# Gathering one expert's tokens at a time, choosing for two streams together, and beginning hyena's output product earlier

## The edit

- The gather ahead of the loop is gone. Each pass of the loop ends with the gather of the next expert (`gather_rows`, `gather_turned` on TensorE, `take` on ScalarE): the rows are picked by one-hot products into a bank of the accumulator in four column groups, copied to SBUF, turned, and copied again. The first expert's gather stands ahead of the loop; the last expert stands behind it with no gather.
- The one-hot matrix is made for one expert at a time (`choose` on VectorE).
- The choice runs for both streams at once, on 64 partitions.
- The context stream's expert sum moves to another buffer, since the context rows stay in use.
- Of hyena's output product for the latent stream, the first six of eight blocks of channels are computed at two places inside the last chunk.

```diff
+            def hyena_out_early(j):
+                for q in range(2):
+                    read_out(pe, plan[f"hy_y{D // HC - 2}1"].tiles + q)
+                hyena_out(0, j, False, range(KB - 2))
...
                     hyena_filters(c, 1)
+                    if not more:
+                        hyena_out_early(0)
                     hyena_back(c, 0, 0)
                     hyena_into(c, 1)
                     if more:
                         hyena_project(c + 1, 1, 0)
+                    else:
+                        hyena_out_early(1)
                     hyena_back(c, 1, HY_SLOTS + 2 * int(more))
...
-                pe.wait_ge(choice_ready, layer + 1)
-                t = plan[f"gather{layer}"].tiles
-                for s in range(streams):
-                    for k in range(KB):
-                        o = open_tile(t)
-                        for j in range(NT):
-                            h = h_main[:, j, :] if streams == 2 and s == 0 else rows_h[:, NT * s + j, :]
-                            mm(o, paired(h, k), chosen[:, NT * s + j, :], j == 0, j == 1,
-                               tile_full[t % 4] if j else None)
-                        t += 1
+                def gather_rows(e):
+                    pe.wait_ge(choice_ready, base.experts + e + 1)
+                    if streams == 2:
+                        for j in range(NT):
+                            for half in range(2):
+                                for s in range(2):
+                                    g = 2 * half + s
+                                    h = h_main[:, j, :] if s == 0 else rows_h[:, NT + j, :]
+                                    mm(acc[32 * g:32 * g + 32, 0, :], chosen[:, NT * s + j, :],
+                                       h[:, half * 512:half * 512 + 512], j == 0, j == 1,
+                                       rows_gathered if j and g == 3 else None, tile_position=(0, 32 * g))
+                    else:
+                        for g in range(4):
+                            j, half = divmod(g, 2)
+                            mm(acc[32 * g:32 * g + 32, 0, :], chosen[:, j, :], h_main[:, j, half * 512:half * 512 + 512],
+                               True, True, rows_gathered if g == 3 else None, tile_position=(0, 32 * g))
+                def gather_turned(e):
+                    pe.wait_ge(gathered_ready, base.experts + e + 1)
+                    for v in range(4):
+                        o, part = acc[:, 1, v * 2 * m:(v + 1) * 2 * m], pair_cols(gathered, v // 2, v % 2)
+                        signal = gathered_turned if v == 3 else None
+                        if streams == 2:
+                            turn(o, part, signal)
+                        else:
+                            mm(o, part, const("lanes2")[:, 0:2 * m], True, True, signal)
...
+                    if not last:
+                        if streams == 2:
+                            pe.wait_ge(late_read, 4 * e + 6)
+                        gather_rows(e + 1)
+                        gather_turned(e + 1)
...
+                gather_rows(0)
+                gather_turned(0)
+                if streams == 2:
+                    pe.sem_inc(late_read, 4)
+                with pe.Fori(0, E_N - 1) as e:
+                    expert(e, False)
+                expert(E_N - 1, True)
...
+                def take(e):
+                    act.wait_ge(rows_gathered, base.experts + e + 1)
+                    nc.scalar.activation(gathered, acc[:, 0, :], ACT.Copy).then_inc(gathered_ready, 1)
+                    act.wait_ge(gathered_turned, base.experts + e + 1)
+                    nc.scalar.activation(taken[:, 0:KB * m].rearrange("p (h v c) -> p h v c", h=2, v=4),
+                                         acc[:, 1, 0:KB * m].rearrange("p (v h c) -> p h v c", h=2, v=4),
+                                         ACT.Copy).then_inc(taken_ready, 1)
...
-                for s in range(streams):
-                    mine = left[:, s * S:(s + 1) * S]
-                    for _ in range(CAP // 8):
-                        step(nc.vector.max(top8[:, :], mine))
...
+                mine = left[0:rows]
...
+                for _ in range(CAP // 8):
+                    step(nc.vector.max(top8[0:rows], mine))
...
+                def choose(e):
+                    nc.vector.tensor_tensor(chosen[:, 0:tiles, :], codes[:, 0:tiles, bass.ds(e, 1)].broadcast_to([P, tiles, CAP]),
+                                            const("iota").unsqueeze(1).broadcast_to([P, tiles, CAP]),
+                                            ALU.is_equal).then_inc(choice_ready, 1)
...
                     ins.then_inc(spread_ready, 1)
+                    if not last:
+                        dve.wait_ge(rows_gathered, base.experts + e + 1)
+                        choose(e + 1)
```

More of the change, by code:

```diff
@@ L372, in plan_moe @@
     plan.add(f"codes{layer}", tiles=1)
-    plan.add(f"gather{layer}", tiles=KB * streams)
     plan.add(f"experts{layer}", loads=MOE_LOADS * E_N, tiles=moe_body_tiles(streams) * E_N, experts=E_N)
@@ L491, in build_program @@
         sink_exp = sb("sink_exp", [P, 4])
-        gate = sb("gate", [P, 2 * NT, E_N])
+        gate = sb("gate", [P, 2 * NT, 32])
         codes = sb("codes", [P, 2 * NT, E_N])
-        top8 = sb("top8", [E_N, 8])
+        top8 = sb("top8", [64, 8])
         act_in = sb("act_in", [P, KB, 2])
@@ L563, in build_program @@
         spread_ready = sem("spread_ready")
+        rows_gathered = sem("rows_gathered")
+        gathered_ready = sem("gathered_ready")
+        gathered_turned = sem("gathered_turned")
         late_full = sem("late_full")
@@ L636, in build_program, with expert_sum @@
         sw_probs = rows_h[:, 3, :].rearrange("p (b c) -> p b c", b=2)
-        xe = [cols_x, scr(0, 4096).rearrange("p (k c) -> p k c", k=KB)]
-        chosen = scr(4096, 2048).rearrange("p (i c) -> p i c", i=2 * NT)
+        ctx_sum = scr(NT * D, NT * D).rearrange("p (j d) -> p j d", j=NT)
+        def expert_sum(i):
+            return rows_h[:, i, :] if i < NT else ctx_sum[:, i - NT, :]
         gate_part = scr(4096, 512)
@@ L642, in build_program @@
         down_part = scr(4608, 512)
+        gathered = scr(5632, 512)
         taken = scr(6144, 512)
@@ L647, in build_program @@
         spread_cols = scr(8192, 512).rearrange("p (i t) -> p i t", i=2 * NT)
[L648 to L652, removed]
+        chosen = scr(8704, 2 * NT * CAP).rearrange("p (i c) -> p i c", i=2 * NT)
+        aff = scratch[0:64, 6656:6912]
+        left = scratch[0:64, 7168:7424]
+        picked = scratch[0:64, 7680:7936]
+        count = scratch[0:64, 8192:8448]
+        zeros = scratch[0:64, 8960:9216]
         logit = scr(6144, 64).rearrange("p (i e) -> p i e", i=2 * NT)
@@ L857, in rows_out, with tile_to_acc @@
                     t += NT
-            def tile_to_acc(stage, n, x, j, last):
+            def tile_to_acc(stage, n, x, j, last, blocks=range(KB)):
                 if plan[stage].acc:
@@ L869, in tile_to_acc @@
                             kk = 4 * half + k
+                            if kk not in blocks:
+                                continue
                             fin = kk == KB - 1
@@ L1150, in hyena_back, with hyena_out @@
                     t += 1
+            def hyena_out(s, j, last, blocks=range(KB)):
+                tile_to_acc(f"hy_out{s}", plan["hy_out0"].loads, lambda k, j: hy_z[:, k, s * S + j * P:s * S + (j + 1) * P],
+                            j, last, blocks)
+            def hyena_out_early(j):
+                for q in range(2):
+                    read_out(pe, plan[f"hy_y{D // HC - 2}1"].tiles + q)
+                hyena_out(0, j, False, range(KB - 2))
             def hyena():
@@ L1179, in pair_cols @@
                 return part.rearrange("p (q c r) -> p q r c", r=2, c=P)[:, q, r, :]
-            def paired(rows, k):
-                return rows.rearrange("p (q c r) -> p q r c", r=2, c=P)[:, k // 2, k % 2, :]
             def experts(layer, during_choice=()):
@@ L1189, in experts @@
                 tiles = NT * streams
+                rows = 32 * streams
                 t = plan[f"logits{layer}"].tiles
@@ L1206, in experts @@
                 o = open_tile(t)
-                for i in range(tiles):
-                    turn(o[0:E_N, i * P:(i + 1) * P], gate[:, i, :], tile_full[t % 4] if i == tiles - 1 else None)
+                for j in range(NT):
+                    for s in range(streams):
+                        mm(o[32 * s:32 * s + 32, j * P:(j + 1) * P], gate[:, NT * s + j, :], ident, True, True,
+                           tile_full[t % 4] if j and s == streams - 1 else None, tile_position=(0, 32 * s))
                 for fill in during_choice:
@@ L1213, in experts @@
                 o = open_tile(t)
-                for i in range(tiles):
-                    turn(o[:, i * E_N:(i + 1) * E_N], picked[:, i * P:(i + 1) * P],
-                         tile_full[t % 4] if i == tiles - 1 else None, size=E_N)
```

(103 more changed lines are left out.)

## The program it belongs to

```python
def expert_choice_ffn(h, router_w, w_gate, w_up, w_down):
    cap = EC_CAPACITY * n // N_EXPERTS            # 2 * 256 / 16 = 32 tokens for each expert
    aff = jax.nn.softmax((h @ router_w).astype(F32), axis=-1)
    gate, idx = lax.top_k(jnp.swapaxes(aff, 1, 2), cap)
    xe = jax.vmap(lambda hb, ib: hb[ib])(h, idx)
    a = jnp.einsum('becd,edf->becf', xe, w_gate)  # 16 experts, 1024 x 1024 each
    u = jnp.einsum('becd,edf->becf', xe, w_up)
    ye = jnp.einsum('becf,efd->becd', jax.nn.silu(a) * u, w_down) * gate[..., None]
    return zeros.at[idx].add(ye)                  # scatter-add back to the rows
```

## Baseline

| what | us |
|---|---|
| time, median of 3 runs (lowest, highest) | 2904.87 (2903.72, 2906.11) |
| the profiled execution's own time | 2905.53 |
| its span in the profile | 2903.7 |
| TensorE busy in the span | 2558.7 (88%) |
| VectorE busy | 1394.1 (48%) |
| ScalarE busy | 437.8 (15%) |
| last chunk of hyena done, output product begins | 1585.8 |
| layer 0: first product of the first expert | 1714.5 |
| layer 0: period of an expert that waited for no DMA (1799.30 to 1827.00) | 27.7 |
| layer 0: end of the last scatter product | 2174.9 |
| layer 1: first product of the first expert | 2427.95 |

### One profiled run, no edit

How to read it: one execution, slowest core, us unless ns; L and a number is a source line. 1 busy time by engine, 2 the same in 40 slices (tenths; PEclk the granted TensorE clock), 3 DMA queues, 4 the chain that set the end, 5 groups by cost and what they waited for, 6 DMA issues and landing times. The chain is left out here.

```text
span 2903.7 us, 34759 instructions
## 1 busy us (share of the span) xinstructions
PE 2558.7 (88%) x13506; PEld 1637.3 (56%) x13506; DVE 1394.1 (48%) x2351; ACT 437.8 (15%) x871; POOL 59.4 (2%) x103
## 2 busy tenths in 40 slices
PE   7999999999999989989996889888886987667775
PEld 7984656899998669944553433333333763222322
DVE  7763522776876277746777522223226442112123
ACT  0000402100100120001110121121210532111111
POOL 1000000000000000010000100000000000000000
PEclk9999999999999999989998999999997998888887
DMA  8568141456457635591123669999996015999996
GB/s 270 184 249 297 45 152 44 142 196 209 160 174 277 234 107 191 175 368 36 58 61 151 255 283 422 422 422 422 422 416 227 30 66 218 422 422 422 421 422 288
DMA packets 233481, 710.07 MB, mean 245 GB/s; under 512 B 12501, under 2 KB 134373, under 8 KB 177968
## 3 DMA queue, kind: packets, MB, share of 16 engines
q1 hardware_dynamic: 223328, 676.37, 60.5%
q0 software_dynamic: 9488, 31.11, 3.1%
q10 hardware_dynamic: 576, 1.35, 0.1%
HBM read 707.64 MB, written 1.15 MB: 244 GB/s over the span
## 5 line engine op out<-in xcount | busy, mean ns | idle before, releaser
L804 PE MATMUL work<-ring,scratch 128*64 128x512 f32 (+1 forms) x3072 | 569.5, 645 | 156.6 <-DMA ring<-in_moe_up 69.7
L804 PE MATMUL work<-rows_h_parts,ring_parts 128*128 128x256 f32 x2816 | 518.0, 285 | 14.2 <-DVE cols_x_parts L1901 12.6
L804 PEld LDWEIGHTS work<-rows_h_parts,ring_parts 128*128 128x128 f32 x2816 | 445.6, 193 | 17.2 <-issue 12.5
L804 PEld LDWEIGHTS work<-ring,scratch 128*64 128x64 f32 (+1 forms) x3072 | 157.3, 127 | 525.6 <-issue 281.7
L804 PE MATMUL work<-cols_x_parts,ring_parts 128*128 128x256 f32 x1408 | 400.5, 284 | 0.0
L1839 DVE TENSOR_TENSOR ring_parts<-ring,ring_parts 128x2048 fp32r<-128x2048 f32 x132 | 302.6, 2292 | 4.5
L804 PE MATMUL work<-cols_x,ring 128*128 128x256 f32 (+1 forms) x896 | 280.9, 473 | 6.2 <-DVE ring L2203 2.9
L804 PEld LDWEIGHTS work<-cols_x_parts,ring_parts 128*128 128x128 f32 x1408 | 272.5, 194 | 1.4
L804 PE MATMUL work<-scratch 128*128 128x256 f32 (+5 forms) x1072 | 221.4, 394 | 37.9 <-issue 27.1
L804 PEld LDWEIGHTS work<-cols_x,ring 128*128 128x128 f32 x896 | 169.5, 191 | 113.5 <-issue 100.6
L804 PE MATMUL acc<-ring_parts,rows_h_parts 128*128 128x512 f32 x704 | 218.0, 391 | 0.0
(11 more groups left out here) (254 smaller groups left out, 2284.3 us busy)
## 6 DMA issues: line engine op xcount, KB each, us to landing
ring<-in_moe_gate SPq DMA_DIRECT2D x128, 1024.0 KB, 24.0
ring<-in_moe_up SPq DMA_DIRECT2D x128, 1024.0 KB, 26.1
ring<-in_moe_down SPq DMA_DIRECT2D x128, 1024.0 KB, 24.5
ring<-in_ffn_w_in SPq DMA_DIRECT2D x88, 1024.0 KB, 6.4
ring<-in_ada_w SPq DMA_DIRECT2D x48, 1024.0 KB, 9.6
ring<-in_ffn_w_out SPq DMA_DIRECT2D x44, 1024.0 KB, 6.6
ring<-in_xa_wkv SPq DMA_DIRECT2D x16, 1024.0 KB, 7.6
ring<-in_da_w_qkv SPq DMA_DIRECT2D x12, 1024.0 KB, 14.4
```

What stands on the lines that cost most here:

```text
L804: ins = nc.tensor.matmul(o, lhsT, rhs, start=start, stop=stop, **kw)
```

## Expected

Layer 0's expert loop, paced by TensorE, was to decide: 111 us of added hand-overs less about 67 us removed gave +44, shaded to +35. Predicted 2938 us, between 2890 and 2985; slower 0.74, same 0.06, faster 0.2.

## Measured

Slower: a run takes 2.8% more time than it did.

The changed kernel takes 2986.47 us (median of 4 runs, 2983.04 to 2988.31) against 2905.49 us for the kernel before on the same chip: a ratio of 1.0278, with a 95% interval of 1.026 to 1.0296, or about 81 us more. The forecast was 2938 us, between 2890 and 2985: the direction was right, the size (33 us) less than half of what came.

What follows compares the result with a forecast made beforehand.

Steps and rivals of the forecast that it cites:

- TensorE, not the weight stream, paces an expert of layer 0: Layer 0's expert loop: TensorE sets the pace, 27.7 us an expert without a DMA wait, so added TensorE work lies on the path.
- about 67 us are removed: Ahead of the experts: 29 us less in layer 0, 15 in layer 1, 4 for the joint choice, some 19 behind the mixer.
- Hyena's early product: Hyena's last chunk: output product fits nearly into TensorE's waits, so of 41.4 us behind the mixer some 19 go.
- the added chain is 7.4 us an expert, 111 us in all: Layer 0's loop, 15 times: wait, gather, copy, turn, copy and hand-offs with TensorE otherwise idle, 7.4 us each, 111 us in all.
- The gather was priced at about 2 us: One expert's gather: 16 column-tiled instructions at 0.11 us, from 64 in 7.07 us, and so about 2 us.
- the 35 us of the prediction: Layer 0's loop: an expert goes from 27.7 to about 35 us with the added hand-over.
- the sum is shaded from +44 to +35: Whole kernel: +111 - 67 = +44 us, shaded to +35 since the loop's few DMA waits in layer 0 vanish.
- the hand-over might overlap VectorE's additions and cost only 4 us an expert: Layer 0's loop, rival: overlapped hand-over costs 4 us an expert, 60 - 67 with vanished waits, about 2885 us; faster had chance 0.2.
- layer 1 hides its hand-over in the waits for loads: Layer 1's loop: no late pieces, paced by its loads, so about 4 us an expert disappear in waits.

## Review

### Why the direction was right and the size too small

The main cause of the loss is the hand-over between experts in layer 0. The gather of the next expert stands behind the scatter, in a chain of wait, product, copy, turn and copy. 15 times it holds TensorE up for 8.9 us on average, about half of it idle, and behind the idle time the work in it and around it mostly runs at the lower clock. Layer 0's loop grew from 460.3 to 609.6 us, 10 us for each hand-over. With the hand-over left out, so that all 16 experts used the first one's tokens, it took 468.6 us; with the same hand-over begun in the wait for the gating it took 470.4 us and the kernel 2846.7 us, 2.0% (1.8 to 2.3) faster than the kernel before.

- That TensorE, not the weight stream, paces an expert of layer 0: right for the changed kernel, where the loads fell to 334 GB/s in the loop, from 417, and the added time showed in full. In the kernel before it held for the first ten experts; in the last six, products waited for loads 11 times, by 0.2 to 0.6 us each.
- That about 67 us are removed: right. Hyena's early product brought layer 0's router forward by 21.6 us (19 forecast; put back, it cost about 21), gather and choice ahead of layer 0's first expert 33.9 (33), layer 1's gather 14.6 (15): 70.1 in all.
- That the added chain is 7.4 us an expert, 111 us in all: this step failed. The loop grew by 149.3 us: the chain itself took 134, the other products some 23 more, and about 8 went with waits that vanished. The prediction had the gather too short and the other products at no change. The waits and copies were sized well: the wait for the late pieces 2.94 us (2.8), copies, turn and their hand-offs 2.3 (2.65). The gather was priced at about 2 us, at the rate of products that stood in dense work; behind a wait of 2.94 us it ran at the lower clock level (granted clock 0.50) and took 3.55 (3.2 to 3.6 over the 15). The other products lost time too: the down product took 8.78 us instead of 7.09 in 14 of the 16 experts (8.6 to 8.8 in six before), the gate and up product 15.5 instead of 13.95 in six. The granted clock of the loop fell from 0.98 to 0.89.
- The proof that this came with the waits: with the four late pieces of the scatter computed and added ahead of the other four, so that the gather's bank comes free earlier, the wait shrank by 2.7 us but the loop by 4.9 for each hand-over, the gather's instructions fell from 1.06 to 0.59 us, the granted clock of the loop rose to 0.96 and the kernel took 2914.4 us. An expert still takes 34.0 us there on average, close to the 35 us of the prediction, which had counted the wait that this kernel no longer has.
- The clock's part isn't a fixed price: in the changed kernel with hyena's output product put back behind its last chunk, layer 0's loop is untouched and has the same 2.94 us waits; it took 597.9 us in its trace instead of 609.6, and three of its 15 gathers ran at the full clock in 1.92 us. What decides it from pass to pass is not shown.
- That the sum is shaded from +44 to +35, since the loop's few waits for loads vanish: about right. They vanished, and gave back some 7 us. (The sums are a few us off: 2905 + 35 is 2940 and not 2938, and 2905 + 60 - 67 - 9, for the cheaper hand-over, is 2889 and not 2885. This changes nothing.)
- That the hand-over might overlap VectorE's additions and cost only 4 us an expert, the strongest way to the other side: not so in the order that the change has, where the gather waits 2.94 us for these additions and the chain takes 8.9 us on average.
- That layer 1 hides its hand-over in the waits for loads: right. Its loop to the end of the kernel grew by 2.3 us, at 422 GB/s.

The prediction took each added operation at the duration it has in a dense stretch and summed; it did not ask at which clock level TensorE would come out of the new waits, though rows of the kernel before hinted at it: behind the same 2.1 us wait for the gating the down product took 7.09 us in ten experts and 8.6 to 8.8 in six, and behind 12 us of idle time hyena's last inverse transform took 6.29 us (3.84 after the change, with the wait filled). The page "TensorE: Matmul & The Clock Gate" of the Trainium skill (Part 1) says that the lower clock is the default and that "activity releases the throttle"; the granted clocks, 0.89 with the waits and 1.00 with them filled, agree.

The loss isn't inherent in gathering one expert at a time. The page "Perfetto Trace Analysis" of the Trainium skill (Optimization Strategy) reads a gap that repeats on the engine that should be saturated as a possible lack of room for the next tile. Here the same 2.94 us stood before 15 gathers because the bank still held a late piece; but no further bank was needed: earlier in the same pass the bank was free.

### What to carry to other kernels

Taking a block of work apart and spreading it over a loop moves it from a place where it ran densely to places where each piece brings its own chain of waits; ask for each piece what the engine does while the hand-offs run, and put it into a wait that is already there. Price work behind a new wait at the lower clock level, and count the neighbours that may run at it too: here 2.7 us less of wait gave 4.9. Give that part a range, since the same loop differed by some 12 us between two traces. If the stage has another limit close behind (here the loads: 29.8 us an expert once nothing else held it, against 27.7 of products), filling the old waits is enough, and more brings nothing.

### What was not expected of the hardware

No single wait in the hand-over was longer than 2.94 us, and the whole chain holds the gather and the turn between its waits; it still brought TensorE to 1.2 GHz in part of each pass (granted 0.50 in a gather, 0.89 over the loop). With the same waits in another run, three of the 15 gathers ran at 2.4 GHz. In the kernel before, single waits of 2.1 us at the gating, between dense products, left 7.09 us down products in ten of sixteen experts and a granted clock of 0.98.
